# Layer 1's keys in SBUF of their own, loaded with its norm weights during layer 0

### Which function is being tuned?

```python
def rmsnorm(x, g):
    xf = x.astype(jnp.float32)
    y = xf * lax.rsqrt(jnp.mean(xf * xf, axis=-1, keepdims=True) + EPS)
    return (y * g.astype(jnp.float32)).astype(x.dtype)
...
def peer_ffn(h, w_q, sub_keys, u, v):
    b, seq, d = h.shape
    tokens = h.reshape((b * seq) // PEER_BLOCK, PEER_BLOCK, d)
    keys = sub_keys.astype(jnp.float32)

    def block(xb):
        q = (xb @ w_q).astype(jnp.float32).reshape(PEER_BLOCK, PEER_HEADS, 2, PEER_HALF)
        s = jnp.einsum('phcd,hckd->phck', q, keys)
        sv, si = lax.top_k(s, PEER_TOPK)
        cand = (sv[:, :, 0, :, None] + sv[:, :, 1, None, :]).reshape(PEER_BLOCK, PEER_HEADS, -1)
        cand_idx = (si[:, :, 0, :, None] * PEER_KEYS + si[:, :, 1, None, :]).reshape(PEER_BLOCK, PEER_HEADS, -1)
        top_s, top_pos = lax.top_k(cand, PEER_TOPK)
        experts = jnp.take_along_axis(cand_idx, top_pos, axis=-1)
        g = jax.nn.softmax(top_s, axis=-1)
        act = jax.nn.gelu(jnp.einsum('phkd,pd->phk', u[experts], xb).astype(jnp.float32))
        return jnp.einsum('phk,phkd->pd', (g * act).astype(v.dtype), v[experts])

    return lax.map(block, tokens).reshape(b, seq, d)
...
def reference(x, norm_mix, norm_ffn, norm_final, ab_w_in, ab_f_bias, ab_lambda, ab_subln, ab_w_out,
              c_w_in, c_sinks, c_w_out, peer_w_q, peer_sub_keys, peer_u, peer_v):
    cos, sin = rope_tables(x.shape[1])
    for l in range(DEPTH):
        h = rmsnorm(x, norm_mix[l])
        j = l // 2
        if l % 2 == 0:
            lam_init = 0.8 - 0.6 * math.exp(-0.3 * l)
            x = x + mixer_fox_diff(h, ab_w_in[j], ab_f_bias[j], ab_lambda[j], ab_subln[j], ab_w_out[j],
                                   lam_init, cos, sin)
        else:
            x = x + mixer_swa(h, c_w_in[j], c_sinks[j], c_w_out[j], cos, sin)
        h = rmsnorm(x, norm_ffn[l])
        x = x + peer_ffn(h, peer_w_q[l], peer_sub_keys[l], peer_u[l], peer_v[l])
    return rmsnorm(x, norm_final)
```

### Which lines change?

`keys` gets one part per layer (8 KB more per partition), and the dynamic DMA scratch, which lies in the same memory, is declared at 8192 bytes. Layer 1's keys are loaded behind block `("out", 0, 0)` in layer 0's mixer, with a semaphore of their own. Layer 1's norm weights are loaded ahead of block `("pq", 0, 3)`, after a wait for `mix_turned`. The wait for the last scores and both loads ahead of `("pq", 1, 0)` go. Bytes and arithmetic stay the same.

```diff
--- before.py
+++ after.py
@@ -65,6 +65,8 @@
 RING = 3
 SBUF_ALIGN = 32
 
+SCRATCH = 8192
+
 SPLIT = [at for at in BLOCK if at[0] != "pq" and at[1] == 0]
 SPLITS = {at: m for m, at in enumerate(SPLIT)}
 HI_RING = 2
@@ -289,7 +291,7 @@
         h_rows = sb("h_rows", [P, D])
         h_t = sb("h_t", [P, C, T])
         gain = sb("gain", [P, 2, D])
-        keys = sb("keys", [P, LISTS, KEYS])
+        keys = sb("keys", [P, DEPTH, LISTS, KEYS])
         ring = sb("ring", [P, RING, C * COLS])
         slots = sb("slots", [P, SLOTS * 2 * D])
         route = sb("route", [P, 6400])
@@ -408,6 +410,7 @@
         gain_part_in = sem("gain_part_in")
         x_part_ready = sem("x_part_ready")
         keys_in = sem("keys_in")
+        keys_late = sem("keys_late")
         zeroed = sem("zeroed")
         fold_ready = sem("fold_ready")
         w_half = sem("w_half")
@@ -527,18 +530,19 @@
             sp.dma_start(scan_s, scan).then_inc(scan_in, 16)
             load_gain(0)
             for n in LOAD_ORDER[3:LATE_BLOCK]:
+                if n == BLOCK["pq", 0, 3]:
+
+                    sp.wait_ge(mix_turned, 1)
+                    load_gain(1)
                 load_block(n)
+                if n == BLOCK["out", 0, 0]:
+                    sp.dma_start(keys[:, 1], keys_t[1]).then_inc(keys_late, 16)
                 if n == BLOCK["pq", 0, 1]:
 
                     assert LAST_USE[BEFORE[n]] == J["in", VF, 1]
-                    sp.dma_start(keys[:], keys_t[0]).then_inc(keys_in, 16)
+                    sp.dma_start(keys[:, 0], keys_t[0]).then_inc(keys_in, 16)
             sp.wait_ge(pick_used, PICKS[0] - 3)
             for n in LOAD_ORDER[LATE_BLOCK:]:
-                if n == BLOCK["pq", 1, 0]:
-
-                    sp.wait_ge(mm_done, J["sc", 0, PEER_HEADS - 1] + 1)
-                    sp.dma_start(keys[:], keys_t[1]).then_inc(keys_in, 16)
-                    load_gain(1)
                 load_block(n)
             sp.wait_ge(h_done, 1)
             for j in range(COPIES):
@@ -1418,7 +1422,7 @@
 
                 heads = HEADS[l][r]
                 if r == 0:
-                    pe.wait_ge(keys_in, 16 * (l + 1))
+                    pe.wait_ge(keys_late if l else keys_in, 16)
                 bank = bank_of("sc", l, r)
                 if l:
                     pe.wait_ge(mm_out, J["pt", 1, heads[-1] // 2] + 1)
@@ -1426,11 +1430,11 @@
                         for j in range(COPIES):
                             h = heads[j // SHARES[1][r]]
                             ins = pe.matmul(bank[j * OWN:(j + 1) * OWN, b * KEYS:(b + 1) * KEYS], pq_own[:, h // 2, h % 2 * 2 + b, :],
-                                            keys[:, 2 * h + b, :], start=True, stop=True)
+                                            keys[:, 1, 2 * h + b, :], start=True, stop=True)
                 else:
                     pe.wait_ge(mm_out, J["pq", 0, r] + 1)
                     for b in range(2):
-                        ins = pe.matmul(bank[:, b * KEYS:(b + 1) * KEYS], pq_t[:, (2 * r + b) % C, :], keys[:, 2 * r + b, :],
+                        ins = pe.matmul(bank[:, b * KEYS:(b + 1) * KEYS], pq_t[:, (2 * r + b) % C, :], keys[:, 0, 2 * r + b, :],
                                         start=True, stop=True)
                 ins.then_inc(mm_done, 1)
 
@@ -1581,7 +1585,7 @@
     from concourse.bass_utils import run_bass_kernel_spmd
 
     maps = laid_out(**inputs)
-    nc = bacc.Bacc("TRN2", target_bir_lowering=False, num_devices=CORES)
+    nc = bacc.Bacc("TRN2", target_bir_lowering=False, num_devices=CORES, dynamic_dma_scratch_size=SCRATCH)
     args = [nc.dram_tensor(name, maps[0][name].shape, mybir.dt.from_np(maps[0][name].dtype), kind="ExternalInput").ap()
             for name in ORDER]
     args.append(nc.dram_tensor("out_rows", (OWN, D), F32, kind="ExternalOutput").ap())
```

### What did one profiled run look like?

The page is one execution under the profiler, slowest core; times in us unless marked ns, Lnnn a source line. Parts: engine busy times, 40 slices in busy tenths (PEclk is TensorE's granted clock), DMA queues, the critical chain, the costliest instruction groups (busy, mean ns, idle before and its releaser), DMA issues.

```text
span 709.9 us, 6160 instructions; the slowest of 8 cores (698.8 to 709.9 us)
## 1 busy us (share of the span) xinstructions
PE 498.4 (70%) x1885; PEld 260.2 (37%) x1885; DVE 378.6 (53%) x965; ACT 256.9 (36%) x709; POOL 172.4 (24%) x171
## 2 busy tenths in 40 slices
PE   4999999899959759676386396496666987533332
PEld 3787777875323223232132132132222634200000
DVE  4576555952383563653743843833434327838443
ACT  5476653143242333242333333423222341524222
POOL 1000000312415324234243143153320003243510
PEclk9999999987868868879889899799999876555555
DMA  9975746988999999999999999999999999999993
GB/s 261 335 246 169 237 177 214 314 278 262 300 343 327 337 330 338 341 340 335 337 335 325 345 320 343 340 326 341 337 329 342 327 319 337 342 334 343 335 341 120
DMA packets 28064, 218.32 MB, mean 308 GB/s; under 512 B 3200, under 2 KB 3584, under 8 KB 4480
## 3 DMA queue, kind: packets, MB, share of 16 engines
q0 software_dynamic: 23040, 167.78, 70.1%
q1 hardware_dynamic: 4896, 50.08, 21.4%
q10 hardware_dynamic: 96, 0.07, 0.0%
HBM read 217.79 MB, written 0.13 MB: 307 GB/s over the span
## 4 chain that ended last, share of the span: by engine, by line
DMA 38%; PE 37%; DVE 11%; issue 8%; ACT 5%; POOL 1%; SPq 0%; POOLq 0%; ACTq 0%; DVEq 0%
DMA slots<-uv,route 35%; PE ps_lg L1449 14%; PE ps_mm L1391 4%; PE ps_mm L1244 3%; DMA ring<-w 3%; PE ps_mm L1251 2%; PE ps_mm L1259 2%; ACT L737 1%; PE ps_mm L1402 1%; PE ps_lg L1444 1%; DVE product L1092 1%; ACT diag L741 1%; POOL slots L577 1%; PE ps_lg L1336 1%; DVE route L1065 1%
## 5 line engine op out<-in xcount | busy, mean ns | idle before, releaser
L1449 PE MATMUL ps_lg<-slots,diag 128*128 128x512 f32 x512 | 273.3, 680 | 117.7 <-ACT diag L741 117.7
L1092 DVE SCALAR_TENSOR_TENSOR product<-slots,h_rows 128x1024 bf16<-128x1024 f32 x160 | 194.1, 1225 | 238.5 <-DMA slots<-uv,route 236.1
L577 POOL DMA_INDIRECT slots<-uv,route x160 | 168.0, 1050 | 455.8 <-PE ps_lg L1449 262.9
L1449 PEld LDWEIGHTS ps_lg<-slots,diag 128*128 128x128 f32 x512 | 102.8, 213 | 286.7 <-ACT diag L741 187.8
L737 ACT ACTIVATE gates<-dots 128x1 f32<-128x1 f32 x160 | 31.9, 200 | 253.4 <-DVE product L1092 253.3
L1444 PE MATMUL ps_lg<-slots,diag 128*32 128x256 f32 x256 | 32.2, 616 | 61.1 <-ACT diag L741 56.8
L741 ACT ACTIVATE diag<-cf,gates 128x128 f32<-128x128 f32 (+1 forms) x160 | 61.7, 385 | 5.2
L891 DVE TENSOR_TENSOR w_lo<-ring,w_hi 128x1024 fp32r<-128x1024 f32 x32 | 37.6, 1221 | 21.7 <-ACT w_hi L607 21.7
L738 ACT ACTIVATE gates<-gates,route 128x1 f32<-128x1 f32 x160 | 47.1, 294 | 5.2
L1444 PEld LDWEIGHTS ps_lg<-slots,diag 128*32 128x32 f32 x256 | 7.1, 140 | 87.0 <-ACT diag L741 80.0
L607 ACT ACTIVATE w_hi<-ring 128x1024 fp32r<-128x1024 f32 x32 | 32.0, 1052 | 14.3 <-DMA ring<-w 14.3
(11 more groups left out here) (204 smaller groups left out, 474.8 us busy)
## 6 DMA issues: line engine op xcount, KB each, us to landing
ring<-w SPq DMA_DIRECT2D x15, 2048.0 KB, 13.6
ring_behind<-w SPq DMA_DIRECT2D x4, 2048.0 KB, 28.5
slots<-uv,route POOLq DMA_INDIRECT x160
ring<-w SPq DMA_DIRECT2D x2, 1024.0 KB, 11.5
slots<-w SPq DMA_DIRECT2D x1, 2048.0 KB, 10.7
keys<-keys_t SPq DMA_DIRECT2D x2, 1024.0 KB, 20.3
gain<-gains SPq DMA_DIRECT2D x2, 512.0 KB, 30.2
route<-masks SPq DMA_DIRECT2D x1, 640.0 KB, 20.9
```

Source lines behind the costliest of these rows:

```text
L577: pool.indirect_dma_start(out=slots[:, s * 2 * D:(s + 1) * 2 * D], out_offset=None, in_=uv[l], in_offset=bass.IndirectOffsetOnAxis(ap=idx[ ...
L1092: dve.scalar_tensor_tensor(out=product[:, k % 2, :], in0=slot(i)[0], scalar=1.0, in1=h_rows[:], op0=ALU.mult, op1=ALU.mult, accum_out=dots ...
L1449: ins = pe.matmul(ps_lg[:, half, :], diag[:, i % DIAGS, :], slot(i)[1][:, half * COLS:(half + 1) * COLS], start=(k == 0), stop=(k == PICKS ...
```

### How long did it take before?

| | before |
|---|---|
| time, median of 3 runs | 705.5 us (705.3 to 707.09) |
| time of the profiled execution | 711.89 us |
| span of its slowest core, core 3 | 709.9 us |
| spans of all cores | 698.8 to 709.9 us |
| PE, DVE, ACT, POOL busy in that span | 70%, 53%, 36%, 24% |
| moved by DMA in that span | 218.32 MB, mean 308 GB/s |
| of it by GpSimd's software queue | 167.78 MB |
| chain that ended last, by engine | DMA 38%, PE 37%, DVE 11% |

### What was expected?

The prediction took the transfer of bytes, not an engine, to bound the kernel from layer 0's channel mixer on. It summed 705.5 - 4.7 (bytes moved) + 0.4 (early norm weights) = 701.2 us, range 698.8 to 704.8 us.

### What happened to the run time?

Change in run time: -0.5%.

The changed kernel takes 701.03 us, the median of 7 runs (699.86 to 704.98), against 705.5 us for the kernel before: ratio 0.995, interval 0.9932 to 0.9968, so 2.3 to 4.8 us less. Three chips were used, called a, b and c.

The account below looks back on a forecast made before the run.

Parts of the forecast that it names:

- The price of the bytes: From layer 0's channel mixer on: 1.57 MB of keys and norm weights leave the backlog, 4.7 us less at 335 GB/s.
- The place of the gain: Layer 1's start: query weights and every gather land 4.7 us earlier, and the gain holds to the transfer-limited end.
- A rival: Layer 1's start alone gives the gain; amid layer 0's gathers, slots hide the bytes: about 701 us; no chance given.
- The early keys free of charge: Layer 0's mixer, 60 to 70 us: 6.3 us of DMA time free, keys need 3.1 us, no wait expected.
- The early norm weights nearly free of charge: At about 113 us: delay up to 1.6 us, mostly absorbed by 3.3 us idle at 150 to 160 us; charged 0.4 us.
- The total: Whole kernel: 701.2 us from 705.5 us; faster by over 0.3%: 0.77, within 0.3%: 0.15, slower by over 0.3%: 0.08.
- The smaller scratch: Gathers: fewer may be in flight, but transfers stay full with two or three, so nothing was charged.
- the prediction's way to the other side: With 8 KB of scratch GpSimd waits for room; 160 gathers each 0.05 us later, 8 us in all, giving 709 us.

Follow-up runs that it names:

- The changed kernel once more: Nothing changed against the changed kernel, run again on chip c, the chip of the kernel with both loads put back: median 706.2 us, 4 executions.

### Why was the prediction right in its total, and where one term was not?

The main cause is that 1 MB of keys left a stretch in which the DMA engines are always busy, and went where they were idle. In the kernel before they are busy 0.99 of the time from 560 to 690 us at 335 GB/s, and as full through layer 0's gathers. The changed kernel took 701.03 us for 705.5 us, ratio 0.995 (0.9932 to 0.9968). With the keys alone moved early and the norm weights left at their old time, it was 0.9953 (0.9906 to 0.9999) of the kernel before, 3.3 us less by the medians. In the means over the cores of one die, which take in more executions, it was 2.8 and 2.7 us less. 1.05 MB at 335 GB/s is 3.1 us.

*The price of the bytes* was forecast as 4.7 us for 1.57 MB, by their size over the rate of the full stretch. That held where it could be resolved. The time from the end of layer 0 to the end of the kernel fell from 157.4 us to 152.6 us, and it was 158.5 us when both loads were put back. Four more loads of the keys, 4.19 MB amid layer 0's gathers that nothing there waits for, moved the end of layer 0 by 11.4 to 13.2 us for 12.5 us worked out at the same rate, and the kernel took 8.6 us more than the kernel before on the same chip, for 8.0 us. The Trainium skill, "DMA: Bandwidth & Descriptors", "Issuing engines are not separate DMA queues", says that transfers started by different engines run on the same 16 DMA engines and interleave; these runs agree: loads from SyncE delayed gathers from GpSimd by their full size.

*The place of the gain.* The prediction took it that the bytes count wherever they are in the full stretch. A rival is that only the queue's order at layer 1's start counts: in the kernel before, the blocks of query weights stood behind the keys and norm weights, and TensorE waited 3.8 us for the third of them. With both loads amid layer 0's gathers, that order is as good as in the changed kernel, and the stretch behind layer 0 was as short, 152.5 us. But layer 0 ended at 547.7 us instead of 541.7 us with both loads at their old time, and the kernel took 707.38 us (one execution), like the kernel before (707.3 us on that chip); the mean span of cores 4 to 7 was 701.2 us over five executions, against 702.1 us. Moving the bytes inside the full stretch gives at most about 1 us.

*The early keys free of charge.* It was expected that the gap around 60 to 70 us holds them, at a DMA share of 0.37. That held: the share rose to 0.77, and with only the keys early layer 0 ended at 542.5 us, against 541.7 and 543.4 us in two kernels that load them late, and 544.4 us on cores 4 to 7 of the kernel before; a cost of up to 1 or 2 us would not show in this.

*The early norm weights nearly free of charge.* This step failed. They were charged 0.4 us, because the DMA engines were idle for a third of 150 to 160 us. That gap was one of single cores (here DMA share 0.67 at a granted clock of 0.82): in the same execution six of the eight cores had 0.98 to 1.00, two of them at 0.82 and 0.84 of the clock. The lower clock alone does not make the gap, as one core at full clock had 0.60 in another execution; and the neighbour of each core with such a gap moved 358 to 385 GB/s meanwhile, so the gap was not unused. On the other cores the DMA engines are full from about 118 us on, so that the 1.6 us of the norm weights moved from one full stretch into another. With them at 113 us layer 0 ended at 544.2 and 546.0 us, with them alone at their old time at 542.5 us: 1.7 to 3.5 us for a charge of 0.4 us. As each end is good to 1 to 2 us, it is not shown that they cost more than their 1.6 us. In return the stretch behind layer 0 got 1.6 to 2.6 us shorter. The two cancel within what can be resolved.

*The total* nevertheless came out at 701.03 us for 701.2 us forecast. On the means over the cores, the stretch behind layer 0 gives 3.8 to 5.9 us where 4.7 us was counted (152.6 and 153.6 us against 157.4 and 158.5 us), and layer 0 takes back 1.7 to 3.5 us. So the hit to 0.2 us is partly luck: on another chip the changed kernel took 706.2 us, 3.3 us less than with both loads put back (1.7 us if an execution with two slowed cores is left out), and only 0.3 us less than the one time of the kernel before there.

*The smaller scratch* was counted as nothing, and the prediction's way to the other side was that GpSimd waits for room in it, for 8 us in all. The kernel before with only the scratch smaller took 707.67 and 708.52 us against 707.3 us, and its mean spans were 700.4 and 702.4 us (cores 0 to 3 and 4 to 7) against 700.4 and 702.1 us. So it did not bring the gain and did not cost 8 us; a cost of up to 1 us cannot be ruled out.

### What carries over to other kernels?

When the DMA engines are full over most of a kernel, a load costs its bytes over the rate of that stretch, whether anything waits for it or not; look for the last gaps ahead of the full stretch and move loads into them, and count nothing for moves within it. Before counting on a gap, look at the same window on all cores: a gap of a single core, slowed or not, is not there for the others, and its neighbour may already be using it. And test the parts of such a change alone, since here the 1 MB of keys carried the gain and the 512 KB of norm weights earned about what they cost, as far as could be resolved.

### What had not been expected of the hardware

The norm weights are one row of 4 KB read once for each of 128 partitions. In the three profiled executions that load them at about 113 us (the third is the one with four loads of keys added), the rate from 118 to 128 us splits the cores: the changed kernel has 262, 346, 344, 261, 249, 334, 259 and 336 GB/s on cores 0 to 7, one slow and one quick core in each neighbouring pair (0 and 1, 2 and 3, and so on). The changed kernel once more has 238 and 331, 247 and 334, 265 and 332, 326 and 234 GB/s, the third 334 and 288, 244 and 339, 256 and 324, 259 and 326 GB/s. In the kernels without this load there, all 40 cores have 285 to 341 GB/s. A core at 250 instead of 310 GB/s for 10 us moves 0.6 MB less, worth 1.8 us, but the quick core of the pair moves more than without the load. Over all cores the mean is about 295 GB/s with the load and 313 GB/s without, an estimate of 0.2 MB or 0.5 us for each core on top of the load's own bytes. That may be a part of the 1.7 to 3.5 us that the norm weights cost in layer 0; it is not shown.

Neighbouring cores share bandwidth, as far as these rates show. From 150 to 160 us, five cores of the eight profiled executions have 185 to 286 GB/s, and their neighbours 385, 383, 380, 378 and 358 GB/s; the others have 304 to 353 GB/s. The Trainium skill, "HBM Reference", "Specifications (TRN2)", says that two cores share the bandwidth of one HBM domain, each getting about 358 GB/s when both are streaming. The trace agrees: the full slices of the page, mostly 330 to 347 GB/s, stay below that, and a core reaches more only while its neighbour moves little. Whether the repeated read of one row makes one core of a pair lose was not tested and stays open.
